# Norms of a fused transformer step: buffers exchanged, rstd kept in PSUM, pooling sums on GpSimd, first-block norms issued a tile ahead

### What does this kernel compute?

```python
def rms_norm(x, g):
    xf = x.astype(jnp.float32)
    y = xf * lax.rsqrt(jnp.mean(xf * xf, axis=-1, keepdims=True) + EPS)
    return (y * g.astype(jnp.float32)).astype(x.dtype)

def trunk_layer(x, mod, lp, k_ctx=None, v_ctx=None):
    sh1, sc1, g1, sh2, sc2, g2, sh3, sc3, g3 = mod
    h = modulate(rms_norm(x, lp['g_ff1']), sh1, sc1)
    x = x + 0.5 * g1 * swiglu(h, lp['w_ff1_in'], lp['w_ff1_out'])
    h = modulate(rms_norm(x, lp['g_mix']), sh2, sc2)
    proj = h @ lp['w_in']            # p, q, k, v and two gates
    ...
    a = pool_mixer(p, lp['w_pool'], lp['pool_scale']) @ lp['w_br_pool']
    att = ...                        # dense (context) or neighbourhood + context keys (latent)
    b = att @ lp['w_br_att']
    merged = gates[:, :, 0] * a + gates[:, :, 1] * b
    x = x + g2 * (merged @ lp['w_out'])
    h = modulate(rms_norm(x, lp['g_ff2']), sh3, sc3)
    x = x + 0.5 * g3 * swiglu(h, lp['w_ff2_in'], lp['w_ff2_out'])
    return x, k, v
```

### What was edited?

The mixer's norms scale x in place (`bufs=0`), so they need no two scratch buffers, but x must be spilled to HBM first. Ln and Exp write back into the PSUM bank of `stat`, which stays taken until the eighth scaling. All scalings go to VectorE; the mixer's squares all go to GpSimd. The attention arrays of tiles 0 and 1 take the places of x tiles 0 and 1 (before: 2 and 3), those of tiles 2, 3 and halo the places of x tiles 2 and 3. So only the norms of tiles 0 and 1 stand in the last block; those of tiles 2, 3 and 4 are woven into the products of tiles 0 and 1. The pooling sums of that half move from VectorE to GpSimd. In block 0, squares to rstd of a tile (`norm_front`) are put ahead of scaling and modulation (`norm_back`), which are spread over the down products. The down products have three PSUM banks (`DN3`) in the last block of the first feed-forward and the first of the second, and two (`DN2`) in block 0.

```diff
-NORMS = [Norm(0, 0, 0, "va", "v", "av", bufs=8), Norm(1, 0, 1, "a", "v", "a")]
-NORMS += [Norm(t, 0, t, "pppppppa", "vvvp", "a") for t in (2, 3, 4)]
-NORMS += [Norm(5 + t, 1, t, "pa", "vvvp", "a") for t in range(5)]
-NORMS += [Norm(10 + t, 2, t, "pa", "v" if t < 2 else "vvvp", "a") for t in range(4)]
+NORMS = [Norm(0, 0, 0, "va", "v", "av", bufs=8), Norm(1, 0, 1, "a", "v", "a", bufs=8)]
+NORMS += [Norm(t, 0, t, "pppa", "v", "a", bufs=8) for t in (2, 3, 4)]
+NORMS += [Norm(5 + t, 1, t, "p", "v", "a", bufs=0) for t in range(5)]
+NORMS += [Norm(10 + t, 2, t, "pa", "v", "a") for t in range(4)]
...
+def mix_norm_order(o, nm, stat_banks):
+    i = nm.i
+    for c in range(8):
+        o.put("sq", i, c)
+        yield 1
+    for _ in range(5):
+        yield 1
+    o.put("stat", i, bank=stat_banks.next())
+    for _ in range(2):
+        yield 1
+    o.put("rstd", i)
+    for _ in range(3):
+        yield 1
+    for c in range(11):
+        if c < 8:
+            o.put("sc", i, c)
+            yield 1
+        if c >= 3:
+            o.put("mod", i, c - 3)
+            yield 1
+def norm_front(o, nm, stat_banks):
+    for c in range(8):
+        o.put("sq", nm.i, c)
+    o.put("stat", nm.i, bank=stat_banks.next())
+    o.put("rstd", nm.i)
+def norm_back(o, nm):
+    for c in range(10):
+        if c < 8:
+            o.put("sc", nm.i, c)
+        if c >= 2:
+            o.put("mod", nm.i, c - 2)
+        yield 1
...
-            if first and step + 1 < ntt:
-                run_all(norm_order(o, NORMS[step + 1], rings["B"]))
+            if first and step == 0:
+                norm_front(o, NORMS[1], rings["N2"])
+            if first and step == 1:
+                gate_up(1)
+            if first and step in (1, 2):
+                norm_front(o, NORMS[2 * step], rings["N2"])
+            if first and 1 <= step <= 3:
+                back = norm_back(o, NORMS[step + 1])
...
+            if back:
+                next(back)
+        if first and step == 0:
+            run_all(norm_back(o, NORMS[1]))
+        if back:
+            run_all(back)
+        if first and step == 1:
+            norm_front(o, NORMS[3], rings["N2"])
...
-            side.append((prev[1], norm_order(o, NORMS[5 + t], rings["B"], gap=4)))
+            if t < 2:
+                side.append((prev[1], mix_norm_order(o, NORMS[5 + t], rings["N"])))
...
-    while left and left[0][0] <= 2:
-        run_all(left.pop(0)[1])
-    d1, s1 = Ring([0, 1, 2, 3, 4, 5]), Ring([6, 7])
-    weave(qk_order(o, 0, "q", d1, s1), 16.0, chain(*[g for _t, g in left]), 40.0)
-    weave(chain(qk_order(o, 0, "k", d1, s1), v_order(o, 0, d1)), 30.0, p_order(o, 0, d1, False), 21.0)
+    for _t, g in left:
+        run_all(g)
+    d1, s1, n1 = Ring([0, 1, 2, 3, 4]), Ring([6, 7]), Ring([5])
+    products = weave_gen(chain(qk_order(o, 0, "q", d1, s1), qk_order(o, 0, "k", d1, s1)), 32.0,
+                         chain(v_order(o, 0, d1), p_order(o, 0, d1, False)), 35.0)
+    weave(products, 67.0, chain(*[mix_norm_order(o, NORMS[5 + t], n1) for t in (2, 3, 4)]),
+          3.0 * MIX_NORM_STEPS)
...
-                take_bank(b, sig["ln"], after("rstd", i))
+                take_bank(b, *SC_AT[i, 7])
...
-                e.activation(out=r, in_=r, func=AF.Exp, scale=-0.5).then_inc(sig["rstd"], 1)
+                e.activation(out=rstd_ap(i), in_=rstd_ap(i), func=AF.Exp, scale=-0.5).then_inc(sig["rstd"], 1)
...
-                e.tensor_tensor(out=TB[NORMS[i].bufs][:, c % NORMS[i].bufs, 0:n], in0=xview(c, NORMS[i].tile),
-                                in1=RS[:, i % 2, 0:n], op=ALU.mult).then_inc(sig["sc_v"], 1)
+                e.tensor_tensor(out=scaled(i, c), in0=xview(c, NORMS[i].tile, NORMS[i].stage),
+                                in1=rstd_ap(i), op=ALU.mult).then_inc(sig["sc_v"], 1)
...
             def psum(half, g, lvl):
-                if half == 0:
-                    return
-                pp, ta, tb, lp = PP[1], PSA[1], PSB[1], PLEN[1][1] + 16
+                pp, ta, tb, lp = PP[half], PSA[half], PSB[half], PLEN[half][1] + 16
...
```

More of the change, by code:

```diff
@@ L268, in norm_order @@
         o.put("mod", i, 7)
+def mix_norm_order(o, nm, stat_banks):
[18 more added lines that the diff above has]
+            yield 1
+MIX_NORM_STEPS = 34
+def norm_front(o, nm, stat_banks):
[10 more added lines that the diff above has]
+        yield 1
 def ada_order(o, us, bank):
@@ L291, in ff_order @@
         first, last = which == 0 and b == 0, b >= NBLK - 1
+        down = rings["DN"]
+        if first:
+            down = rings["DN2"]
+        elif b == 0 or which == 0 and last:
+            down = rings["DN3"]
         while side and side[0][0] <= step and not last:
@@ L303, in gate_up @@
             if riders:
-                o.put(*o.rider[gu], bank=rings["DN"].next())
+                o.put(*o.rider[gu], bank=down.next())
                 if jj == 1:
                     o.give_back("ada", riders[jj][0])
+        back = None
         if cur:
@@ L318, in ff_order @@
         for m in range(8):
-            if m == 4 and cur:
+            if m == 4 and cur and not (first and step == 1):
                 gate_up(1)
@@ L322, in ff_order @@
             if prev:
-                o.put("dn", which, prev[0], tiles[prev[1]], m, bank=rings["DN"].next())
+                o.put("dn", which, prev[0], tiles[prev[1]], m, bank=down.next())
                 if which == 1 and prev[0] == NBLK - 1:
@@ L476, in make_order @@
     o = Order()
-    rings = {"A": Ring([0, 1, 2, 3]), "B": Ring([4, 5]), "C": Ring([6, 7]), "DN": Ring([4, 5, 6, 7])}
+    rings = {"A": Ring([0, 1, 2, 3]), "B": Ring([4, 5]), "C": Ring([6, 7]), "DN": Ring([4, 5, 6, 7]),
+             "N": Ring([4]), "DN3": Ring([5, 6, 7]), "N2": Ring([4, 5]), "DN2": Ring([6, 7])}
     o.put("xload", 0)
@@ L483, in make_order @@
     ada_order(o, range(0, 4), bank)
-    o.put("stat", 0, bank=rings["B"].next())
+    o.put("stat", 0, bank=rings["N2"].next())
     ada_order(o, range(4, 8), bank)
@@ L557 @@
     "consts condb qg "
-    "sq_a sq_p sq_v stat ln rstd sc_v sc_p xn_a xn_v "
+    "sq_a sq_p sq_v stat ln rstd sc_v xn_a xn_v "
     "ada adap mod der gate up sil hb dn y "
@@ L666, in build_program @@
         SIL = mem(oF + 4096, 4096, F32, "p (s t) -> p s t", s=2)
[L668 to L676, removed]
+        QT = (mem(oX[0], 8192, BF16, "p (h t) -> p h t", h=4), mem(oS, 8192, BF16, "p (h t) -> p h t", h=4))
+        KT = (mem(oX[0] + 8192, 8192, BF16, "p (h t) -> p h t", h=4),
+              mem(oX[2], 10240, BF16, "p (h t) -> p h t", h=4))
+        VB = (mem(oX[1], 8448, BF16, "p (i h f) -> p i h f", i=8, h=4),
+              mem(oX[3], 10560, BF16, "p (i h f) -> p i h f", i=10, h=4))
+        KCT = mem(oX[3] + 11616, 4096, BF16, "p (h t) -> p h t", h=4)
+        VC = mem(oX[2] + 10240, 4224, BF16, "p (i h f) -> p i h f", i=4, h=4)
+        RC = mem(oX[3] + 10560, 32, F32, "p (s c) -> p s c", s=2)
+        ON = mem(oX[3] + 10592, 1024, BF16, "p (s t) -> p s t", s=2)
         YT = mem(oYT, 8192, BF16, "p (g t) -> p g t", g=4)
@@ L686, in build_program @@
         SG = mem(oF, 8192, F32, "p (s t) -> p s t", s=4)
-        MRG = ([mem(oX[2] + 8192 + 2048 * j, 2048, BF16) for j in range(4)]
-               + [mem(oX[3] + 2048 * j, 2048, BF16) for j in range(4)],
+        MRG = ([mem(oX[0] + 8192 + 2048 * j, 2048, BF16) for j in range(4)]
+               + [mem(oX[1] + 2048 * j, 2048, BF16) for j in range(4)],
                [mem(oG + 2048 * j, 2048, BF16) for j in range(8)])
@@ L695, in build_program, with rstd_ap @@
             nb = ns * (ls + 16) * 4
-            o_b = oF if half == 0 else oX[3] + 8192
-            o_dt = ([oX[3] + 8448, oX[3] + 10496] if half == 0
+            o_p, o_a, o_b = (oS, oTB, oTB + nb) if half == 0 else (oXH, oRS, oX[1] + 8192)
+            o_dt = ([oX[1] + 8448, oX[1] + 10496] if half == 0
                     else [oXH + nb, oXH + nb + 2048, o_b + nb, oRS + nb])
-            PP.append(mem(oXH, nb, F32, "p (s l) -> p s l", s=ns))
-            PSA.append(mem(oRS, nb, F32, "p (s l) -> p s l", s=ns))
+            PP.append(mem(o_p, nb, F32, "p (s l) -> p s l", s=ns))
+            PSA.append(mem(o_a, nb, F32, "p (s l) -> p s l", s=ns))
             PSB.append(mem(o_b, nb, F32, "p (s l) -> p s l", s=ns))
             DT.append([mem(x, 2048, BF16) for x in o_dt])
+        def rstd_ap(i):
+            return bank_ap(BANK["stat", i])[:, 0:TT_ALL[NORMS[i].tile][1]]
         def bank_ap(b):
@@ L708, in pair_ap, with xtile, xview @@
             return psum_t[:, b * 512:(b + 2) * 512].rearrange("p (h n) -> p h n", h=2)[:, :, 0:n]
-        def xview(c, t):
-            n = TT_ALL[t][1]
-            return XT[t][:, c, :] if t < 4 else XH[:, c, 0:n]
+        def xtile(t, stage):
+            return XH if t == 4 else XT[(t + 2) % 4 if stage == 2 else t]
+        def xview(c, t, stage):
+            return xtile(t, stage)[:, c, 0:TT_ALL[t][1]]
         def xnview(c, t):
@@ L716, in xnview, with scaled @@
             return XN[:, c, t0:t0 + n]
```

(105 more changed lines are left out.)

40 lines of the change are left out of this document (5 added, 35 removed).

### Where does the old version spend its time?

One profiled execution on the slowest core, in us unless ns is written; L12 is line 12 of the kernel. 1 busy time (PEld: TensorE's weight loads), 2 busy tenths in 40 slices (PEclk: granted clock), 3 DMA queues, 4 the chain that ended last, 5 costly groups with the idle time before them and its releaser, 6 DMA issues.

```text
span 1618.5 us, 25417 instructions; the slowest of 8 cores (1613.5 to 1618.5 us)
## 1 busy us (share of the span) xinstructions
PE 1479.9 (91%) x8548; PEld 696.4 (43%) x8548; DVE 942.3 (58%) x1660; ACT 492.7 (30%) x739; POOL 181.7 (11%) x253
## 2 busy tenths in 40 slices
PE   1679999999999995698889998999899999999998
PEld 1224554455554442243444444444344444444443
DVE  2256666566666664465546554455466666666666
ACT  1552111111111125755646775054521111111110
POOL 2141000000000012300001220121200000000000
PEclk9889999999999997799999999999999999999999
DMA  9943333443333132456225555464322222122105
GB/s 169 241 91 57 66 66 57 69 71 66 66 66 57 36 92 104 91 130 147 48 60 141 128 141 163 78 157 78 53 40 40 39 40 40 35 34 37 26 1 208
DMA packets 35787, 134.69 MB, mean 83 GB/s; under 512 B 5072, under 2 KB 5200, under 8 KB 33616
## 3 DMA queue, kind: packets, MB, share of 16 engines
q0 software_dynamic: 22560, 79.88, 29.1%
q1 hardware_dynamic: 13104, 53.18, 9.9%
HBM read 191.95 MB, written 20.97 MB: 132 GB/s over the span
## 4 chain that ended last, share of the span: by engine, by line
PE 82%; ACT 4%; DMA 4%; issue 4%; DVE 4%; POOL 1%; DVEq 0%; ACTq 0%; POOLq 0%; SPq 0%
PE ps L852 49%; PE ps L912 19%; PE ps L1101 3%; DMA arena<-wts 3%; PE ps L1090 3%; PE ps L944 2%; PE ps L889 2%; PE ps L1059 1%; ACT arena L1145 1%; PE ps L1036 1%; DMA arena<-xin 1%; DVE arena L1326 1%; DVE arena L1263 1%; POOL arena L1559 1%; ACT arena L1173 0%
## 5 line engine op out<-in xcount | busy, mean ns | idle before, releaser
L852 PE MATMUL ps<-arena 128*128 128x512 bf16 (+1 forms) x4096 | 925.0, 374 | 20.7 <-DMA arena<-wts 6.1
L852 PEld LDWEIGHTS ps<-arena 128*128 128x128 bf16 x4096 | 397.4, 99 | 461.8 <-issue 52.9
L1326 DVE SCALAR_TENSOR_TENSOR arena<-ps,arena 128x512 f32<-128x512 f32 (+1 forms) x792 | 515.8, 713 | 7.2 <-PE ps L912 6.7
L912 PE MATMUL ps<-arena 128*128 128x512 bf16 (+1 forms) x1584 | 364.0, 370 | 29.6 <-DVE arena L1326 17.2
L1156 ACT ACTIVATE arena<-ps 128x512 f32<-128x512 f32 (+1 forms) x198 | 113.4, 573 | 810.6 <-PE ps L852 810.5
L1318 DVE TENSOR_TENSOR arena<-arena,ps 128x512 bf16<-128x512 f32 (+1 forms) x198 | 130.3, 658 | 371.6 <-PE ps L852 345.2
L912 PEld LDWEIGHTS ps<-arena 128*128 128x128 bf16 x1584 | 153.3, 98 | 206.5 <-issue 57.6
L1544 POOL DMA_DIRECT2D arena<-wts x150 | 80.2, 537 | 1117.3 <-PE ps L852 572.2
L1145 ACT ACTIVATE arena<-arena 128x512 bf16<-128x512 f32 (+1 forms) x108 | 80.3, 776 | 43.3 <-DVE arena L1263 23.0
L1263 DVE TENSOR_TENSOR arena<-arena 128x512 f32<-128x512 f32 (+1 forms) x92 | 60.9, 683 | 53.0 <-ACT arena L1136 37.1
L1221 ACT ACTIVATE arena<-ps 128x1024 bf16<-128x1024 f32 (+2 forms) x96 | 76.5, 830 | 15.6 <-PE ps L1036 15.4
(11 more groups left out here) (94 smaller groups left out, 692.1 us busy)
## 6 DMA issues: line engine op xcount, KB each, us to landing
arena<-wts POOLq DMA_DIRECT2D x150, 512.0 KB, 6.5
arena<-xin SPq DMA_DIRECT2D x8, 1024.0 KB, 14.0
xspill<-arena SPq DMA_DIRECT2D x4, 2048.0 KB, 6.5
arena<-xspill SPq DMA_DIRECT2D x4, 2048.0 KB, 14.3
yoT<-arena SPq DMA_DIRECT2D x32, 256.0 KB, 2.2
arena<-ebias SPq DMA_DIRECT2D x12, 640.0 KB, 6.2
arena<-ebias SPq DMA_DIRECT2D x8, 768.0 KB, 4.5
nkT<-arena SPq DMA_DIRECT2D x8, 256.0 KB, 5.0
```

The costliest lines, as they stand in the source:

```text
L852: mm = e.matmul(bank_ap(b)[:, 0:n], lhsT=w[:, kc, cs], rhs=xnview(kc, t), start=kc == 0, stop=kc == 7)
L912: mm = e.matmul(bank_ap(bk)[:, 0:n], lhsT=w[:, jj, m * 128:(m + 1) * 128], rhs=HB[:, HB_TURN[which, b, t] % 2, jj, 0:n], start=jj == 0, st ...
L1326: e.scalar_tensor_tensor(out=xview(m, t), in0=bank_ap(BANK["dn", which, b, t, m])[:, 0:n], scalar=DER[:, 6 * which + 2, m, cond:cond + 1], ...
```

### What were the times without the change?

| | before |
|---|---|
| median time | 1619.88 us |
| the profiled execution's own time | 1620.03 us |
| its span (slowest core) | 1618.5 us |
| TensorE busy over the span | 1479.9 us, 91% |
| VectorE, ScalarE, GpSimd busy | 942.3, 492.7, 181.7 us |
| 80 to 130 us (blocks 0 and 1 begin): TensorE, VectorE, ScalarE, GpSimd busy | 38.8, 28.8, 30.2, 19.7 us of 50 |
| 600 to 740 us (end of the first feed-forward, products of tiles 0 and 1): the same | 101.9, 78.5, 86.6, 30.7 us of 140 |

### What was expected?

TensorE (91% busy) was taken to bound the kernel, but not where the change acts, where in-order VectorE and ScalarE queues hold the steps. 27 + 10 - 5 + 8 = 40 us saved gave 1580 us, range 1566 to 1596.

### What happened to the run time?

New time over old: 1.0024, so close to no change.

The changed kernel takes 1624.21 us, the median of 11 runs (lowest 1623.44), beside 1620.12 us for the kernel before, now also of 11 runs. The ratio is 1.0024, with a 95% interval of 1.0014 to 1.0034: slower by a quarter of a per cent, where 40 us less were forecast. Executions in which the cores of one die ran visibly longer at a lower granted clock (three of these 11) count in no ratio of this document. The profiled execution took 1624.97 us; its span is 1623.4 us.

The account below looks back on a forecast made before the run.

Parts of the forecast that it names:

- Step 1: Last block of the first feed-forward: three steps fall from 22 to about 12 or 13 us each, minus 27 us.
- Step 2: Products of tiles 0 and 1, norms of 2, 3, 4 beside them: ScalarE's 65 us sets the pace, minus 10 us.
- Step 3: Pooling sums on GpSimd: about 2.7 us each, twice VectorE's, so TensorE waits for the last group, plus 5 us.
- Step 4: Block 0, where TensorE idles: rstd ready a tile ahead recovers about 8 us.
- the case for a slower kernel: Sums and squares fill GpSimd, holding TensorE; VectorE's scalings make down products wait on fewer banks: about 1630 us, chance 0.05.

### Why was the prediction wrong?

**The main cause of the measured outcome.** The change did win its time in the last block of the first feed-forward: the first q product begins at 642.2 us instead of 661.4. It then lost all of it in the products of tiles 0 and 1, which took 109 us up to the first attention score instead of 86. Up to the last pooling product TensorE was busy for 73 us, 70 before; its idle time doubled. The largest loss that one edit gives back is a PSUM bank. The norms woven in beside the products keep their statistics and rstd in a bank of their own, so the products had a ring of five banks, used in turn, instead of six. TensorE came round to a bank whose k norm had only just been started, and waited 12.2 us in five waits. With the sixth bank given back, and nothing else but one bank less for the statistics of the q and k norms, the kernel took 1609.72 us: a ratio to the kernel before of 0.9936, where the change as made has 1.0024. That is 14 us, enough to turn the sign.

**A second loss as large, in two layers.** TensorE waited 9.8 us for v's weights, which were still loaded behind p's though v was now used first. With v's weights first the kernel took 1621.06 us, only 3 us less, because VectorE's cast of v was then blocked for 13.0 us by a run of 16 squares on GpSimd. TensorE waited 7.9 us for the multiplication behind that cast, again because the ring of five had come round. With the squares shared with ScalarE again as well, it took 1608.21 us, ratio 0.9926: 16 us below the change by the ratios. So either repair alone, the bank or the weights with the squares, turns the sign. The two were not run together, and part of what each removes is a wait for the same ring, so their sum is not known.

**Step 1: the last block's steps fall from 22 to 12 or 13 us, minus 27.** The direction was right, the size somewhat large. The gain up to the first q product is 19 us, 21.6 if the 2.4 us already lost by block 9 are added back. The 22 us had been read from one pair of norm matmuls (615.8 to 637.9); the pairs beside it are 20.1 and 19.2 us apart. And only one step shrank to 13. Gate products of tiles 2, 3 and 4 begin at 594.5, 607.5 and 624.5 us, steps of 13.0 and 17.0 us where they were 13.7 and 22.4; most of the gain lies behind them, 17.7 us from tile 4's gate product to the first q product instead of 35.6. How much of it the in-place scaling brings, and how much the two norms that left this stretch, no run shows.

**Step 2: the products take 75 us instead of 85, ScalarE setting the pace at 65.** This step failed, by far the largest error: up to the last pooling product they took 104 us. ScalarE was busy for only 54 us of that time, and it was not the limit. I summed the busy time of each engine and took the largest for the length of the stage. The length was set by things that no such sum holds: how many banks a ring has, in which order the weights come, and two engines getting in each other's way. The diff showed all of the first two: a ring of six cut to five, and a weight order left alone while the order of use was changed.

**Step 3: sums on GpSimd cost 5 us.** The sign was wrong. A sum took 2.0 to 2.4 us there, not 2.7, and the wait for the last pooling product was 5.1 us, about as before (4.6). Put back on VectorE, the sums made the kernel 8 us slower than the change as made (ratio to the kernel before 1.0073). VectorE's queue was the scarcer thing.

**Step 4: rstd a tile ahead recovers 8 us in block 0.** Block 0 ended 1 us later. The look-ahead does save time: with the order of before and the banks as changed, block 0 ended at 145.0 us instead of 133.8. But with that same old order block 0 had ended at 132.7 us in the kernel before, so the rest of the change takes 12 us away there. It left the down products two banks instead of four and put eight scalings per tile on VectorE instead of six. Which of these weighs more no run shows; TensorE's waits in block 0 were mostly for additions to free those two banks (9.7 us), and they grew to 15.5 us when the eight scalings were put ahead of the down products (1626.52 us). I had named "fewer banks" only in the case for a slower kernel, and gave it 5 in 100.

**The range.** 1566 to 1596 us was far too narrow for a change that moves banks, queues, loads and norms at once. The case for slower had one of the right mechanisms, down products waiting on fewer banks, and a wrong one, pooling and squares filling GpSimd: GpSimd was well filled in one place only (16.5 us of 640 to 660), and there it was the unbroken run that hurt, once v's weights came in time.

### What carries over to other kernels?

Count the PSUM banks before the microseconds: a buffer moved from SBUF to PSUM is paid for by every ring that shrinks, and a ring is too short when it comes round to a bank whose release needs several engines in series. When a stage's order of use is changed, change the order of its loads with it. The busiest engine's sum is a lower bound of a stage and no forecast; when a wait is removed, look at once for the one that was hidden under it.

### What did the runs show of the hardware?

**A VectorE cast can stand still while GpSimd works.** Casts of 128x512 from SBUF to SBUF, 0.42 us as a rule, took 13.0 us beside 16 back-to-back GpSimd squares, 5.0 us beside eight of them, and 3.46 us beside a run of 4.60 us; each ended 0.3 us after the run ended. VectorE's instructions with one operand in PSUM were not held up: beside that run of 4.60 us a scaling took 0.68 us and a multiplication 0.74, and in the changed kernel no scaling took over 0.69 us and no addition over 0.76. The Trainium skill, page "SBUF — State Buffer", section "Who interferes with whom", says that VectorE and GpSimd share one port pair, that casts can run in a mode that needs it, and that whoever comes second blocks fully until the first has finished. The traces agree, with these durations, and add that the cast stayed blocked through a whole run of GpSimd instructions, not through one of about 1.0 us. In the profile such a cast counts as busy, so a list of waits names VectorE and never GpSimd.

**Idle time costs twice.** After the wait for weights the first v products ran slower: 12 matmuls in 5.22 us at 655.7, against 16 in 3.62 us later. The granted clock from 640 to 660 us is 0.68, and from 640 to 665 us 0.73. With the waits shortened (v's weights first, squares shared) it is 1.00 over 640 to 665 us.
